# Weighted sum of a head pair: near value tiles against all four query classes in one 512-column matmul

### What does this kernel compute?

```python
for window, dilation in ((128, 1), (512, 4), (2048, 16)):
    p = exp(scores - m); l = sum(p)
    o = einsum('bdhnqk,bdhnkc->bdhnqc', p, values) / l     # float32
attn = einsum('pbsh,pbshd->bshd', softmax(lses), outs)     # the three patterns merged
attn = attn * silu(g_attn)
mix  = concatenate([attn, y]);  out = mix @ w_out;  hid + rms_norm(out)
```

### What was edited?

All four classes' transposed probabilities are now kept at once (a buffer of four instead of a ring of three). A pair's weighted sum is one step behind the second k block: five float32 matmuls of 512 columns with the near tiles, then eight of 128 with the classes' own. VectorE gates a pair with two instructions, one per head, instead of eight. Room is found by letting the near values share the buffer of the own ones, and the gated rows that of the gate; so two values' copies wait for other transposes, and the next gate waits for the store of the gated rows. The last pair's sum stands whole behind the first step of the output projection; before, two of its classes stood ahead of the last transposes, one behind them and one behind that first step.

```diff
@@ Plan, for each pair
                 if j and tb == 0:
                     n = PAIR_BLOCK["k", j, 0].n
-                    step("part", n, 0)
-                    step("part", n, 1)
-                    step("weigh", j - 1, 0)
-                    step("part", n, 2)
-                    step("part", n, 3)
+                    step("block", n)
                     turn_p(j - 1, 3)
                     continue
                 pair_block("k", j, tb)
-                if j:
-                    step("weigh", j - 1, tb)
+                if j and tb == 1:
+                    step("weigh", j - 1)
...
-        step("weigh", PAIRS - 1, 0)
-        step("weigh", PAIRS - 1, 1)
         turn_p(PAIRS - 1, 3)
@@ rooms
-        v_near = h("v_near", [P, BACK])
+        v_near = v_own[:, 0:BACK]
-        probs_t = [h(f"probs_t{r}", [P, KEY_TILES, P]) for r in range(PROBS_RING)]
-        gate = h("gate", [P, LOC])
-        mixed = h("mixed", [P, LOC])
+        probs_t = h("probs_t", [P, CLASSES, KEY_TILES, P])
+        gate = place(nc, "gate", upto_at, [P, LOC])
+        mixed = gate
@@ VectorE
-                def gating(j, a):
-                    n = j * CLASSES + a
-                    dve.wait_ge(weighed, n + 1)
-                    if a == 0 and j:
-                        dve.wait_ge(attn_out, 16 * j)
+                def gating(j):
+                    dve.wait_ge(weighed, j + 1)
                     wait_taken(dve, PAIR_BLOCK["g", j, 0])
                     for half in range(2):
                         r = slice(half * HEAD_DIM, (half + 1) * HEAD_DIM)
                         ins_ = dve.scalar_tensor_tensor(
-                            out=view_cols(mixed[:, :])[r, a, :], in0=weighed_ps(j, a)[r, half * CQ:(half + 1) * CQ],
-                            scalar=0.5, in1=view_cols(gate[:, :])[r, a, :], op0=ALU.mult, op1=ALU.mult)
+                            out=view_cols(mixed[r, :]), in0=weighed_ps[r, :, half * CQ:(half + 1) * CQ], scalar=0.5,
+                            in1=view_cols(gate[r, :]), op0=ALU.mult, op1=ALU.mult)
                     ins_.then_inc(gated, 1)
@@ ScalarE
-                    elif tb == 2 and j:
-                        wait_turn(act, ("turn_v", j - 1, 3))
+                    elif tb == 2:
+                        wait_turn(act, ("turn_v", j, 1))
...
                     if j:
-                        act.wait_ge(gated, CLASSES * j)
+                        act.wait_ge(attn_out, 16 * j)
                     act.activation(gate[:, :], proj[b.bank][:, 0:LOC], ACT.Tanh, scale=0.5).then_inc(g_tanh_made, 1)
@@ TensorE
-                    dst = weighed_ps(j, a)
-                    for t in range(KEY_TILES):
-                        v = v_tok[:, a + 2 * t if t < OWN_TILES else NEAR_TILE + t - OWN_TILES, :]
-                        last = pe.matmul(dst, v, probs_t[a % PROBS_RING][:, t, :], start=(t == 0), stop=(t == KEY_TILES - 1))
+                    for t in range(OWN_TILES, KEY_TILES):
+                        pe.matmul(weighed_ps, v_tok[:, NEAR_TILE + t - OWN_TILES, :], probs_t[:, :, t, :],
+                                  start=(t == OWN_TILES), stop=False)
+                    for t in range(OWN_TILES):
+                        for a in range(CLASSES):
+                            last = pe.matmul(weighed_ps[:, a, :], v_tok[:, a + 2 * t, :], probs_t[:, a, t, :],
+                                             start=False, stop=(t == OWN_TILES - 1 and a == CLASSES - 1))
                     last.then_inc(weighed, 1)
...
                 pe.wait_ge(masked, UNITS)
-                weigh(PAIRS - 1, 2)
                 for n in range(KO - LATE_TILES):
                     project(n)
                     if n == 0:
-                        weigh(PAIRS - 1, 3)
+                        weigh(PAIRS - 1)
```

More of the change, by code:

```diff
@@ L74 @@
 BACK_MASK = BACK + 2 * (CLASSES - 1)
-PROBS_RING = CLASSES - 1
 PAIRS = HEADS // 2
@@ L368, in build @@
         ident = k("ident", [P, P])
+        upto_at = k.at
         upto = k("upto", [P, P])
@@ L646, in probs_t_free @@
                 y_kept(eng)
[L647 to L655, removed]
+            if j and a == 0:
+                eng.wait_ge(weighed, j)
+        weighed_ps = ps[:, 7, :].rearrange("p (c q) -> p c q", c=CLASSES)
         out_ps = [[ps[:, 0, :], ps[:, 1, :]], [ps[:, 2, :], ps[:, 5, :]]]
@@ L821, in _ @@
                     if b.kind == "v" and b.is_last and b.i:
-                        pool.wait_ge(gated, CLASSES * b.i)
+                        pool.wait_ge(gated, b.i)
                         pool.dma_start(attn_d[:, b.i - 1, :], mixed[:, :]).then_inc(attn_out, 16)
@@ L1098, in take_front @@
                     probs_t_free(dve, j, a)
-                    dve.tensor_copy(probs_t[a % PROBS_RING][:, 0:FRONT_TILES, :],
+                    dve.tensor_copy(probs_t[:, a, 0:FRONT_TILES, :],
                                     turn_bank(key)[:, 0:FRONT].rearrange("p (t q) -> p t q", q=P))\
                         .then_inc(turn_read[RING.bank(key)], 1)
-                def gating(j, a):
-                    n = j * CLASSES + a
-                    dve.wait_ge(weighed, n + 1)
-                    if a == 0 and j:
-                        dve.wait_ge(attn_out, 16 * j)
+                def gating(j):
+                    dve.wait_ge(weighed, j + 1)
                     wait_taken(dve, PAIR_BLOCK["g", j, 0])
@@ L1152, in _ @@
                     if j:
-                        gating(j - 1, 0)
                         low_k(j, 0)
@@ L1157, in _ @@
                             low_k(j, tb)
-                            gating(j - 1, tb)
+                            if tb == 2:
+                                gating(j - 1)
                         low_q(j)
@@ L1164, in _ @@
                     make_gate(j)
-                gating(PAIRS - 1, 0)
                 def low_out(n):
@@ L1185, in low_attn @@
                                       ALU.subtract).then_inc(attn_lo_made, 1)
-                    gating(PAIRS - 1, i + 1)
                     if i == 0:
@@ L1205, in _ @@
                         if which == [1]:
-                            gating(PAIRS - 1, 3)
+                            gating(PAIRS - 1)
                     elif kind == "attn":
@@ L1430, in take_v @@
                         if j:
-                            wait_turn(act, ("turn_v", j - 1, 1))
+                            wait_turn(act, ("turn_v", j - 1, 3))
                         else:
                             rows_turned(act)
-                    elif tb == 2 and j:
-                        wait_turn(act, ("turn_v", j - 1, 3))
+                    elif tb == 2:
+                        wait_turn(act, ("turn_v", j, 1))
                     elif tb == 3:
@@ L1449, in keep_v @@
                     if j:
-                        act.wait_ge(weighed, j * CLASSES)
+                        act.wait_ge(weighed, j)
                     seen = turn_bank(key)[:, 0:V_TILES[part] * P].rearrange("p (t f) -> p t f", f=P)
@@ L1467, in keep_back_p @@
                     probs_t_free(act, j, a)
-                    act.activation(probs_t[a % PROBS_RING][:, FRONT_TILES:KEY_TILES, :],
+                    act.activation(probs_t[:, a, FRONT_TILES:KEY_TILES, :],
                                    turn_bank(key)[:, 0:BACK].rearrange("p (t q) -> p t q", q=P), ACT.Copy).then_inc(turn_read[RING.bank(key)], 1)
@@ L1547, in _ @@
                     elif kind == "pair":
-                        act.wait_ge(gated, UNITS)
+                        act.wait_ge(gated, PAIRS)
                         act.activation(mix_hi[:, KA - 1, :], mixed[:, :], ACT.Copy).then_inc(attn_hi_made, 1)
@@ L1764, in turn_p, with weigh @@
                     last.then_inc(turned, 1)
[L1766 to L1777, removed]
+                def weigh(j):
+                    for a in range(CLASSES):
+                        wait_read(pe, ("turn_p_front", j, a))
+                        wait_read(pe, ("turn_p_back", j, a))
+                    wait_read(pe, ("turn_v", j, TB - 1))
+                    if j:
+                        pe.wait_ge(gated, j)
                     else:
                         pe.wait_ge(y_made, X_TILES)
-                    dst = weighed_ps(j, a)
-                    for t in range(KEY_TILES):
-                        v = v_tok[:, a + 2 * t if t < OWN_TILES else NEAR_TILE + t - OWN_TILES, :]
-                        last = pe.matmul(dst, v, probs_t[a % PROBS_RING][:, t, :], start=(t == 0), stop=(t == KEY_TILES - 1))
+                    for t in range(OWN_TILES, KEY_TILES):
+                        pe.matmul(weighed_ps, v_tok[:, NEAR_TILE + t - OWN_TILES, :], probs_t[:, :, t, :],
+                                  start=(t == OWN_TILES), stop=False)
+                    for t in range(OWN_TILES):
+                        for a in range(CLASSES):
+                            last = pe.matmul(weighed_ps[:, a, :], v_tok[:, a + 2 * t, :], probs_t[:, a, t, :],
```

(1 more changed line is left out.)

### What does the profiler show before the change?

The page is one execution under the profiler, slowest core; times in us unless marked ns, Lnnn a source line. Parts: engine busy times, 40 slices in busy tenths (PEclk is TensorE's granted clock), DMA queues, the critical chain, the costliest instruction groups (busy, mean ns, idle before and its releaser), DMA issues.

```text
span 861.2 us, 13147 instructions; the slowest of 8 cores (852.2 to 861.2 us)
## 1 busy us (share of the span) xinstructions
PE 823.6 (96%) x5263; PEld 759.1 (88%) x5263; DVE 419.2 (49%) x738; ACT 357.9 (42%) x724; POOL 190.2 (22%) x143
## 2 busy tenths in 40 slices
PE   2789989999999999999999999999999999999897
PEld 2567788888888888889999999999999999999685
DVE  4686686565565656655332423323242332414564
ACT  5565553534535446354332414233251332423442
POOL 2672121311312312303322211222211122220000
PEclk9999999999999999999999999999999999999999
DMA  8440030220110201102311201212211021210871
GB/s 225 147 124 0 25 74 1 50 49 1 50 40 10 50 25 25 50 18 91 98 50 49 56 26 26 55 49 57 49 37 44 26 56 49 57 49 7 265 267 49
DMA packets 63827, 53.33 MB, mean 62 GB/s; under 512 B 4348, under 2 KB 57784, under 8 KB 63384
## 3 DMA queue, kind: packets, MB, share of 16 engines
q1 hardware_dynamic: 63288, 50.54, 21.0%
q0 software_dynamic: 480, 1.97, 0.6%
HBM read 49.48 MB, written 3.01 MB: 61 GB/s over the span
## 4 chain that ended last, share of the span: by engine, by line
PE 87%; DVE 5%; DMA 3%; SPq 1%; POOL 1%; ACT 1%; issue 1%; DVEq 0%; POOLq 0%; ACTq 0%
PE ps L1583 20%; PE ps L1585 20%; PE ps L1584 19%; PE ps L1783 5%; PE ps L1762 3%; PE ps L1622 2%; PE ps L1694 2%; PE ps L1605 2%; DVE conv_out L868 2%; PE ps L1736 2%; DMA wo_raw<-in_w_out 2%; PE ps L1851 1%; PE ps L1852 1%; PE ps L1853 1%; DMA x_tok_last<-in_x 1%; PE ps L1733 1%
## 5 line engine op out<-in xcount | busy, mean ns | idle before, releaser
L1583 PE MATMUL ps<-u_hi,w_hi 128*128 128x256 f32 (+4 forms) x1056 | 362.7, 344 | 2.3 <-POOL w_lo L755 2.3
L1585 PE MATMUL ps<-u_hi,w_lo 128*128 128x256 f32 (+4 forms) x1056 | 351.2, 333 | 0.0
L1584 PE MATMUL ps<-u_lo,w_hi 128*128 128x256 f32 (+4 forms) x1056 | 350.7, 332 | 0.0
L755 POOL TENSOR_TENSOR w_lo<-w_raw,w_hi 128x1024 fp32r<-128x1024 f32 x50 | 123.0, 2459 | 535.9 <-ACT w_hi L1235 535.9
L1583 PEld LDWEIGHTS ps<-u_hi,w_hi 128*128 128x128 f32 x1056 | 200.4, 190 | 13.5 <-issue 2.7
L1585 PEld LDWEIGHTS ps<-u_hi,w_lo 128*128 128x128 f32 x1056 | 199.7, 189 | 13.2
L1584 PEld LDWEIGHTS ps<-u_lo,w_hi 128*128 128x128 f32 x1056 | 200.4, 190 | 10.9
L868 DVE SCALAR_TENSOR_TENSOR conv_out<-conv_in,taps,conv_out 128x512 f32<-128x512 f32 (+1 forms) x132 | 121.5, 921 | 14.4 <-ACT conv_out L1276 11.2
L1288 ACT ACTIVATE tanh<-conv_out 128x512 f32<-128x512 f32 (+1 forms) x44 | 26.4, 599 | 102.4 <-DVE conv_out L868 102.4
L1405 ACT ACTIVATE keys_hi<-ps 128x352 fp32r<-128x352 f32 (+4 forms) x40 | 14.9, 394 | 125.9 <-PE ps L1585 125.8
L1127 DVE TENSOR_TENSOR keys_lo<-ps,keys_hi 128x352 fp32r<-128x352 f32 (+4 forms) x40 | 16.7, 435 | 89.7 <-ACT keys_hi L1405 89.7
(11 more groups left out here) (205 smaller groups left out, 1055.2 us busy)
## 6 DMA issues: line engine op xcount, KB each, us to landing
w_raw<-in_w_in SPq DMA_DIRECT2D x52, 512.0 KB, 4.4
wo_raw<-in_w_out SPq DMA_DIRECT2D x16, 512.0 KB, 17.7
x_tok<-in_x SPq DMA_DIRECT2D x14, 512.0 KB, 7.2
x_tok_last<-in_x SPq DMA_DIRECT2D x2, 512.0 KB, 7.7
front_masks<-in_masks SPq DMA_DIRECT2D x1, 1024.0 KB, 5.8
y_d<-y POOLq DMA_DIRECT2D x1, 1024.0 KB, 4.3
y_tok<-y_d SPq DMA_DIRECT2D x1, 1024.0 KB, 14.9
x_res<-in_x SPq DMA_DIRECT2D x1, 1024.0 KB, 19.1
```

The lines of the kernel that those rows point to most:

```text
L755: pool.tensor_tensor(w_lo[t % LOW_RING][:, :, :], w_raw[t % LOW_RING][:, :, :], w_hi[t % HIGH_RING][:, :, :].bitcast(F32), ALU.subtract).t ...
L1583: pe.matmul(dst, hi[:, kk, :], u_of[kk], start=(kk == 0), stop=False)
L1584: pe.matmul(dst, hi[:, kk, :], u_of[KT + kk], start=False, stop=False)
L1585: last = pe.matmul(dst, lo[:, kk, :], u_of[kk], start=False, stop=(kk == KT - 1))
```

### How fast was the old version?

| | before |
|---|---|
| time, median of 3 | 860.17 us |
| profiled execution, its time | 862.92 us |
| its span, slowest core | 861.2 us |
| cores' spans | 852.2 to 861.2 us |
| TensorE matmul busy | 823.6 us (96%) |
| VectorE, ScalarE, GpSimd busy | 419.2, 357.9, 190.2 us |
| chain that ended last, TensorE's share | 87% |
| line 1783, the weighted sum | 448 passes, 55.0 us |

### What was expected?

The prediction took TensorE to set the time, running without a gap in a pair. From 860.2 us it took 2.1 for seven pairs and added 0.2 for the tail: 858.3 us, range 856.3 to 861.0.

### Did it help?

Slower: a run takes 1.9% more time than it did.

The changed kernel takes 877.24 us (median of 4 runs, 877.16 to 877.61) against 860.51 us before (4 runs, 860.09 to 861.24): a ratio of 1.0194, 95% interval 1.0177 to 1.0212. It is slower, by 16.7 us, and outside the range of the prediction.

The account below looks back on a forecast made before the run.

Parts of the forecast that it names:

- TensorE runs without a gap, and only its durations count: In a pair, TensorE sets the time without a gap; a class costs 1.56 us and a pair 6.24.
- The wide pass at 0.42 to 0.44 us: In the sum, a 512-column float32 pass, without a profile row, estimated at four times 0.106 to 0.111 us.
- A gain of 0.2 to 0.4 us a pair, mostly from three switches less between sum and projection: Per pair on TensorE: three of four switches (0.24 us) and at most 0.1 us of streaming go; about 2.1 over seven.
- The new waits, of the values' copies and of the gate for the store, as cheap: In the pairs, these waits cost ScalarE about half a microsecond and leave projection banks free in time.
- The end at +0.2 us: Last pair, whole sum behind first output step: fourth step ends near 820.0 at full clock, 822 if halved; tail +0.2.
- The rival for a slower kernel, a halved clock at the end and nothing saved: Last pair: idle 796.2 to 802.42 halves the clock, 2.8 and 2 us more, wide passes save nothing; near 862.5; slower 0.21.

Follow-up runs that it names:

- both places put back: The changed kernel with each pair's sum behind the last k block and the last pair summed class by class at its old places: 862.78 us, ratio 1.0018.

### Why was the prediction wrong?

The prediction was a faster kernel, and it came out 16.7 us slower. The main cause is the place of the sum, not its form. Before, the fourth class's sum (1.48 us) stood between the last k block and the q block, and with q's 2.96 us it covered the 4.1 us that pass behind the last k block until ScalarE and GpSimd have split the weights of v into a high and a low part. The change put the whole sum two blocks earlier, so q alone was left and TensorE waited 1.20 us for v's low weights in each of seven pairs, 8.4 us by the list of waits and 10.1 between starts. Put behind the last k block, the sum of the changed kernel hides all seven waits, and the kernel took 866.06 us instead of 877.24. In the old kernel, moving just that one class's sum behind v's first block brought the same seven waits and a ratio of 1.0107. The second cause is the end of the last pair, where the sum moved behind the first output step. With the old order there alone the changed kernel took 872.23 us, 5.0 less; with the pairs' sum already behind the last k block, it took off 3.3 (866.06 to 862.78).

- **"TensorE runs without a gap, and only its durations count": the step that failed.** In the order before that was so in every pair but the first; with the sum elsewhere TensorE waited 8.4 us for v's low weights, a wait that the prediction did not have at all. The trace before held the warning: in the first pair, which has no earlier pair to sum, TensorE waited 1.20 us for them at 414.38 in core 2, the only such wait in eight pairs. That price times seven was there to be read.

```profile
414.38 0.40 PE L1583 MATMUL ps<-u_hi,w_hi 128*128 128x352 f32 x1 [1.20 <-POOL w_lo L755]
```

- **The wide pass at 0.42 to 0.44 us: right.** Ten passes took 4.29 us, 0.429 each. The sum of a pair took 5.99 us; four sums of 1.48 us had taken 5.92.
- **A gain of 0.2 to 0.4 us a pair, mostly from three switches less between sum and projection: wrong.** With both places put back, a pair takes 50.89 us against 50.82 and the kernel 1.0018 of the time before (0.9999 to 1.0037). The 0.24 us of the three switches does not show in the pair: the sum itself is 0.07 longer, and the second k block takes 4.08 us, where it took 3.89 before. Why that block runs slower isn't settled.
- **The new waits, of the values' copies and of the gate for the store, as cheap: right for TensorE.** It waited 0.2 us for the values' copies and never for the gate. On ScalarE the wait for the store was at times larger than the half microsecond forecast: with both places put back, two of eight gates in core 7 stood 2.14 and 2.22 us behind it, the others at most 0.33.
- **The end at +0.2 us: mis-sized, and read from one core.** It measured 3.3 to 5.0 us. The forecast let the late sum hide behind the loading of output weights, for which core 2 had waited 3.7 us in the profile before. Core 1 had waited 1.1 us, cores 4 and 6 not at all; there was little to hide behind. In core 1 the first output step and the sum behind it now take 11.6 us (815.05 to 826.66), 2.4 us of it because that step ran at a clock of 0.50. From the first output step to the end of the span that core takes 60.4 us, where it took 54.3 (802.55 to 856.9).
- **The rival for a slower kernel, a halved clock at the end and nothing saved, named the lesser cause.** The halved clock after the longer idle came on the slowest core, but the rival's end was 862.5. The 877.24 needed the seven waits, which it didn't have.

On how far a wide matmul helps, the Trainium skill's "Perfetto Trace Analysis", section Matmuls, says: "Larger matmuls are more efficient than smaller matmuls, when possible." The runs do not bear that out for these float32 products: the wide sum took 5.99 us against 5.92. The same page of the Trainium skill, section Matmul Optimizations, asks for matmuls back to back, since the engine scales its power with its use. The trace agrees in core 1, with a clock of 0.50 behind the idle 3.35 us; cores 2 and 5, idle for 1.7 and 1.6 us there, kept a clock of 1.00.

### What carries over to other kernels?

Before moving work on an engine that never waits, ask what runs on other engines while that work runs, and set the chain's length against what will be left to cover it: here 4.1 us until the weights are split, against 4.44 us of cover before and 2.9 after. A stage without the work, here the first pair, often shows the wait bare. A slack found in one core's trace is to be looked up in the others before it is spent, as the slowest core is the one that counts.

### What was not expected of the hardware?

A float32 matmul with 512 moving columns cost as much as four with 128: 0.429 us a pass against 4 x 0.106. In one execution of the changed kernel the wait for the stored attention rows' low part was 1.6 to 1.7 us on cores 0, 2, 5 and 6 and 3.2 to 3.5 us on cores 1, 3, 4 and 7, and the second four had the longest spans (874.5 to 875.4 us against 867.2 to 870.8). What sets the cores apart there is open. Nor did the wait alone decide the clock: of the four cores with the short one, 0 and 6 fell to 0.50, while 2 and 5 stayed at 1.00.
